# An eight-core hybrid attention and delta-rule layer: reordered weight loads, scan tiles handed over in halves, and a regrouped output chain

### Which function is being tuned?

```python
z = h @ w_in                                    # h = rms_norm(x)
aq, ak, av, dqkv, db, da, dz, gate_logits = split(z)
y_att = sliding_window_sink_attention(aq, ak, av, attn_sinks)
dqkv = silu(causal_short_conv(dqkv, conv_w))
o = gated_delta_rule(l2_normalize(dq), l2_normalize(dk), dv, g, beta)   # g, beta from da, db
o = o * rsqrt(mean(o * o, axis=-1) + EPS)
y_dn = o * dn_norm_w * silu(dz)
gates = sigmoid(gate_logits + b_gate)
merged = g_att * (y_att @ w_branch_attn) + g_dn * (y_dn @ w_branch_delta)
x = x + merged @ w_out
x = x + square(relu(rms_norm(x, norm_mlp_w) @ w_mlp_up)) @ w_mlp_down
return rms_norm(x, final_norm_w)
```

### What does the change do?

- Own slots 13 to 22 stand earlier in the queue, ahead of the last window blocks; slots 23 to 27 and the bias rows no longer stand behind the wait for the last convolution, only the load of `x_own` still does.
- Two places of the ring are now made of two halves of 0.5 MB each, a half of `v` and a half of `tt`, each loaded by its own DMA. The places of the scan come one at a time, when one block of the scan has read them (slots 33, 36, 37, 39, and two at 40), where before they came as three at slot 35 and three at slot 39. The ring still ends with 19 places.
- `params` and `w_bd` are packed in front of `x_t` and come with its first of four loads, not by loads of their own on two queues.
- On TensorE one own slot goes ahead of the transposes of key pairs, and one part of a window block ahead of the attention scores; the small beta and decay products wait for their weights later.
- In the chain from `o` to `y`, VectorE begins when the first of the two groups of products is done; the two steps on ScalarE between (a logarithm and an exponential for the query norm) and one round trip to VectorE give way to one formula on VectorE; and the transposed `y` is copied in two halves, one by ScalarE and one by VectorE, with the first slot of the branch product between.

The products of the MLP are unchanged.

```diff
--- before.py
+++ after.py
@@ tables @@
+HEAD = N_PAR + KT * B32
...
-        (35, (("v", 0), ("tt", 0), ("x", 0))),
-        (39, (("v", 2 * D), ("k", 2 * D), ("tt", 2 * D)))]
+        (33, (("v", 0, "tt", 0),)),
+        (36, (("v", D, "tt", D),)),
+        (37, (("x", 0),)),
+        (39, (("v", 2 * D, "tt", 2 * D),)),
+        (40, (("v", 3 * D, "tt", 3 * D), ("k", 2 * D)))]
...
-for _n, _w in (("x", KT * S), ("k", NH * S), ("v", NB * NH * P), ("raw", RK * D), ("vtmp", 2 * S),
+for _n, _w in (("par", N_PAR), ("wbd", KT * B32), ("x", KT * S), ("k", NH * S), ("v", NB * NH * P), ("raw", RK * D), ("vtmp", 2 * S),
                ("own", KT * P), ("sub", 3 * D), ("arg", 2 * D), ("qt", NH * C), ("att", 2 * S + P),
-               ("zaq", S), ("wbd", KT * B32), ("const", N_CONST), ("dz", S), ("ga", S), ("gd", S), ("x1", S),
-               ("yt", S), ("par", N_PAR), ("small", N_SMALL), ("ring", RING_0 * SLOT)):
...
+        def area(name, off):
+            return (flat if name in MAP else lflat)(name, D, off)
+
         def ring(s):
+
+            if ring_place(s) < RING_0:
+                at_ring = SLOT * ring_place(s)
+                return area("ring", at_ring), area("ring", at_ring + D)
+            name, off, *other = ADDED[ring_place(s) - RING_0]
+            return area(name, off), area(*(other or (name, off + D)))
+
+        def whole(s):
+
             if ring_place(s) < RING_0:
                 return flat("ring", SLOT, SLOT * ring_place(s))
-            name, off = ADDED[ring_place(s) - RING_0]
-            return (flat if name in MAP else lflat)(name, SLOT, off)
+            name, off, *other = ADDED[ring_place(s) - RING_0]
+            return None if other else (flat if name in MAP else lflat)(name, SLOT, off)
...
                         sp.wait_ge(own_mm, done("dq"))
                     elif grown == [5]:
-                        sp.wait_ge(vn_mm, NB)
-                        sp.wait_ge(r_ok, 2)
-                        sp.wait_ge(su_mm, NB)
+                        sp.wait_ge(vn_mm, 2)
                     elif grown == [6]:
-                        sp.wait_ge(vn_mm, 2 * NB)
-                        sp.wait_ge(r_ok, 2 * (NB - 1))
+                        sp.wait_ge(vn_mm, 4)
+                    elif grown == [7]:
+                        sp.wait_ge(su_mm, 4)
+                    elif grown == [8]:
+                        sp.wait_ge(vn_mm, 6)
+                    elif grown == [9]:
+                        sp.wait_ge(vn_mm, 8)
                     elif s >= RING_0:
                         sp.wait_ge(own_mm, s - ring_size(s) + 1)
-                    sp.dma_start(ring(s), w_own[s]).then_inc(own_in[ring_place(s)], 16)
-
-            sp.dma_start(flat("par", N_PAR), params).then_inc(par_in, 16)
+                    if whole(s) is not None:
+                        sp.dma_start(whole(s), w_own[s]).then_inc(own_in[ring_place(s)], 16)
+                    else:
+                        for kk in range(2):
+                            sp.dma_start(ring(s)[kk], w_own[s, :, D * kk:D * kk + D]).then_inc(own_in[ring_place(s)], 16)
+
+            cuts = [0, HEAD + 2 * S, HEAD + 4 * S, HEAD + 6 * S, HEAD + 8 * S]
-                sp.dma_start(xt[:, 2 * i:2 * i + 2, :], x_t[:, 2 * i:2 * i + 2, :]).then_inc(x_in[i], 16)
+                sp.dma_start(arena[:, cuts[i]:cuts[i + 1]], x_t[:, cuts[i]:cuts[i + 1]]).then_inc(x_in[i], 16)
...
-            load_own(13)
+            load_own(13, 14)
             load_kv(14)
-            load_own(14)
+            load_own(15, 16, 17)
             load_kv(15)
-            load_own(*range(15, 23))
+            load_own(*range(18, 23))
+            sp.dma_start(lflat("bias", 3 * S), row_params).then_inc(rows_in, 16)
+            load_own(*range(23, 28))
             sp.wait_ge(conv_ok, N_KV)
             sp.dma_start(x1, x_own).then_inc(rows_in, 16)
-            sp.dma_start(lflat("bias", 3 * S), row_params).then_inc(rows_in, 16)
-            load_own(*range(23, N_SLOTS))
+            load_own(*range(28, N_SLOTS))
...
-            pool.wait_ge(wbd_in, 16)
-            pool.wait_ge(par_in, 16)
+            pool.wait_ge(x_in[0], 16)
...
             kv_block(6)
+            own_slot("aq", 2)
             key_pairs_t()
-            own_slot("aq", 2)
             own_slot("aq", 3)
             grams(1)
             kv_block(7)
             pe.wait_ge(acc_a, ACCS.index("aq") + 1)
             queries_t()
             own_slot("ga", 0)
+            kv_block(8, range(0, 1))
             scores()
-            kv_block(8, range(0, 5))
+            kv_block(8, range(1, 5))
             key_square_rows(1)
             kv_block(8, range(5, KT))
...
-                pe.matmul(ps[64 * half:64 * half + 64, 4, P * c:P * c + P], qT[:, h, :], ST[:, h, :], start=c == 0,
-                          stop=True, skip_group_check=True)
+                m = pe.matmul(ps[64 * half:64 * half + 64, 4, P * c:P * c + P], qT[:, h, :], ST[:, h, :], start=c == 0,
+                              stop=True, skip_group_check=True)
+            m.then_inc(o_mm, 1)
...
-                m = pe.transpose(ps[:, 2, P * c:P * c + P], dz[:, P * c:P * c + P], ident)
-            m.then_inc(ytr_mm, 1)
+                m = pe.transpose(ps[:, 2 + c // 2, P * c:P * c + P], dz[:, P * c:P * c + P], ident)
+                if c % 2:
+                    m.then_inc(ytr_mm, 1)
...
-            half_rows("brd", 0, y_rows, range(4), half_mm)
+            half_rows("brd", 0, y_rows, range(1))
+            pe.wait_ge(y_ok, 2)
+            half_rows("brd", 0, y_rows, range(1, 4), half_mm)
...
-            act.wait_ge(qss_mm, 1)
-            act.activation(lnq, ps[:, 3, 0:4], ACT.Ln, bias=eps_c).then_inc(oa_ok, 1)
-            act.wait_ge(oa_ok, 1)
-            act.activation(a2, lnq, ACT.Exp, scale=-1.0, bias=lnq2_c).then_inc(oa_ok, 1)
             act.wait_ge(oms_ok, 1)
-            act.activation(lms, oss, ACT.Ln, scale=1.0 / 128, bias=eps_c).then_inc(of_ok, 1)
-            act.wait_ge(ot_ok, 1)
+            act.activation(lms, oss, ACT.Ln).then_inc(of_ok, 1)
+            act.wait_ge(of_ok, 1)
             act.activation(lms, lms, ACT.Exp, scale=-0.5, bias=lnq_c).then_inc(of_ok, 1)
             act.wait_ge(ytr_mm, 1)
-            act.activation(zq[:, 0:S], ps[:, 2, :], ACT.Identity, scale=par["dnw"]).then_inc(yt_ok, 1)
+            act.activation(zq[:, 0:256], ps[:, 2, 0:256], ACT.Identity, scale=par["dnw"]).then_inc(yt_ok, 1)
...
+            dve.wait_ge(qss_mm, 1)
+            dve.tensor_scalar(q_eps, ps[:, 3, 0:4], EPS, EPS * EPS, ALU.mult, ALU.add).then_inc(oa_ok, 1)
             dve.wait_ge(o_dve, 1)
+            dve.wait_ge(o_mm, 2)
...
-            dve.wait_ge(oa_ok, 2)
-            dve.tensor_tensor(oss, oss, a2, ALU.mult).then_inc(oms_ok, 1)
-            dve.wait_ge(of_ok, 1)
-            dve.tensor_tensor(lms, lms, lnq, ALU.add).then_inc(ot_ok, 1)
+            dve.wait_ge(oa_ok, 1)
+            dve.scalar_tensor_tensor(out=oss, in0=oss, scalar=1.0 / (P * P), in1=q_eps, op0=ALU.mult, op1=ALU.add).then_inc(oms_ok, 1)
...
+            dve.wait_ge(ytr_mm, 2)
+            dve.tensor_scalar(zq[:, 256:S], ps[:, 3, 256:S], par["dnw"], None, ALU.mult).then_inc(y_ok, 1)
```

More of the change, by code:

```diff
@@ L44 @@
 N_CONST = 0
-for _n, _w in (("tri", P), ("ident", P), ("later", P), ("mask_a", C), ("tri_own", P), ("fold", P),
+for _n, _w in (("tri", P), ("later", P), ("tri_own", P), ("ident", P), ("mask_a", C), ("fold", P),
                ("sum32", 16), ("pick", 4), ("key_mask", P)):
@@ L100 @@
 _at = 0
-for _n, _w in (("x", KT * S), ("k", NH * S), ("v", NB * NH * P), ("raw", RK * D), ("vtmp", 2 * S),
+for _n, _w in (("par", N_PAR), ("wbd", KT * B32), ("x", KT * S), ("k", NH * S), ("v", NB * NH * P), ("raw", RK * D), ("vtmp", 2 * S),
                ("own", KT * P), ("sub", 3 * D), ("arg", 2 * D), ("qt", NH * C), ("att", 2 * S + P),
-               ("zaq", S), ("wbd", KT * B32), ("const", N_CONST), ("dz", S), ("ga", S), ("gd", S), ("x1", S),
-               ("yt", S), ("par", N_PAR), ("small", N_SMALL), ("ring", RING_0 * SLOT)):
+               ("zaq", S), ("const", N_CONST), ("dz", S), ("ga", S), ("gd", S), ("x1", S),
+               ("yt", S), ("small", N_SMALL), ("ring", RING_0 * SLOT)):
     MAP[_n] = _at
@@ L117, with build @@
 LATE_N = _at
-def build(nc, x_t, x_own, w_kv, w_bd, w_own, params, row_params, consts, scr_g, out):
+def build(nc, x_t, x_own, w_kv, w_own, row_params, consts, scr_g, out):
     with ExitStack() as ctx:
@@ L191, in small @@
             return flat("small", n, at_small[0] - n)
-        ones, eps_c, lnq_c, lnq2_c, zero_c = small(P), small(1), small(1), small(1), small(1)
+        ones, eps_c, lnq_c, zero_c = small(P), small(1), small(1), small(1)
         sp_y, sp_t = small(64), small(64)
@@ L199, in build @@
         mx, es, den = small(8), small(8), small(8)
-        ego, lnq, a2, oss, lms = small(4), small(4), small(4), small(4), small(4)
+        ego, q_eps, oss, lms = small(4), small(4), small(4), small(4)
         ssx, rsx = small(2), small(2)
```

(33 more changed lines are left out.)

### What does the profiler show before the change?

How to read it: one execution, slowest core, us unless ns; L and a number is a source line. 1 busy time by engine, 2 the same in 40 slices (tenths; PEclk the granted TensorE clock), 3 DMA queues, 4 the chain that set the end, 5 groups by cost and what they waited for, 6 DMA issues and landing times.

```text
span 315.9 us, 4716 instructions; the slowest of 8 cores (309.8 to 315.9 us)
## 1 busy us (share of the span) xinstructions
PE 290.8 (92%) x1930; PEld 176.4 (56%) x1930; DVE 157.6 (50%) x316; ACT 117.7 (37%) x210; POOL 47.5 (15%) x31
## 2 busy tenths in 40 slices
PE   0799999999999999999996999998979999999992
PEld 0257785865677666666662557777835433333320
DVE  0832735885767999999960014869442200000001
ACT  2935456259676627442453312345210000000001
POOL 2008323231403033000095200001000000000000
PEclk9999999999999999999997899999999999999998
DMA  7997799973691633689988989999599999999980
GB/s 154 322 282 253 206 304 299 298 240 123 166 315 52 199 100 101 201 251 304 330 258 250 340 294 327 328 295 356 197 307 309 338 352 336 347 343 342 349 342 33
DMA packets 14789, 83.27 MB, mean 264 GB/s; under 512 B 2576, under 2 KB 2864, under 8 KB 6448
## 3 DMA queue, kind: packets, MB, share of 16 engines
q1 hardware_dynamic: 12816, 80.03, 78.6%
q10 hardware_dynamic: 1952, 2.94, 3.5%
HBM read 82.69 MB, written 0.28 MB: 263 GB/s over the span
## 4 chain that ended last, share of the span: by engine, by line
PE 45%; DVE 24%; DMA 18%; ACT 9%; issue 3%; SPq 0%; ACTq 0%; DVEq 0%
DMA arena<-w_own 10%; PE ps L452 10%; PE ps L409 8%; DVE arena L1240 6%; PE ps L464 5%; PE ps L816 4%; DVE arena L1360 4%; DMA arena<-scr_g 3%; DVE arena L1363 3%; DVE arena L1280 3%; DMA arena<-w_kv 3%; DMA scr_g<-arena 2%; PE ps L866 2%; PE ps L746 2%; PE ps L736 2%
## 5 line engine op out<-in xcount | busy, mean ns | idle before, releaser
L452 PE MATMUL ps<-arena 128*64 128x512 f32 x328 | 78.1, 603 | 4.2 <-issue 3.0
L409 PE MATMUL ps<-h_hi,w_hi 128*128 128x512 f32 x128 | 53.1, 414 | 1.7 <-DVE w_lo L1212 1.7
L409 PE MATMUL ps<-h_hi,w_lo 128*128 128x512 f32 x128 | 50.5, 395 | 0.0
L409 PE MATMUL ps<-h_lo,w_hi 128*128 128x512 f32 x128 | 50.4, 393 | 0.0
L452 PEld LDWEIGHTS ps<-arena 128*64 128x64 f32 x328 | 22.1, 137 | 44.3 <-issue 40.6
L1240 DVE SCALAR_TENSOR_TENSOR arena<-ps,arena 128x511 f32<-128x511 f32 (+2 forms) x48 | 35.9, 748 | 14.1 <-ACT arena L916 12.8
L365 POOL TENSOR_TENSOR w_lo<-arena,w_hi 128x1024 fp32r<-128x1024 f32 x11 | 26.5, 2405 | 89.4 <-ACT w_hi L904 89.4
L409 PEld LDWEIGHTS ps<-h_hi,w_hi 128*128 128x128 f32 x128 | 24.3, 190 | 16.7 <-issue 7.2
L409 PEld LDWEIGHTS ps<-h_hi,w_lo 128*128 128x128 f32 x128 | 24.3, 190 | 5.5
L409 PEld LDWEIGHTS ps<-h_lo,w_hi 128*128 128x128 f32 x128 | 24.4, 190 | 4.8 <-issue 0.2
L916 ACT ACTIVATE arena<-ps,arena 128x512 f32<-128x512 f32 x16 | 11.0, 685 | 36.8 <-DVE ps L1229 36.8
(11 more groups left out here) (223 smaller groups left out, 397.4 us busy)
## 6 DMA issues: line engine op xcount, KB each, us to landing
arena<-w_own SPq DMA_DIRECT2D x56, 1024.0 KB, 11.8
late<-w_own SPq DMA_DIRECT2D x9, 1024.0 KB, 13.6
arena<-w_kv SPq DMA_DIRECT2D x16, 512.0 KB, 5.5
arena<-x_t SPq DMA_DIRECT2D x4, 512.0 KB, 9.7
arena<-scr_g ACTq DMA_DIRECT2D x4, 512.0 KB, 11.2
late<-row_params SPq DMA_DIRECT2D x1, 768.0 KB, 8.7
arena<-consts ACTq DMA_DIRECT2D x1, 426.0 KB, 6.4
late<-scr_g ACTq DMA_DIRECT2D x1, 256.0 KB, 11.7
```

What stands on the lines that cost most here:

```text
L409: m = pe.matmul(out_ap, lhs[a], rhs[b], start=first and n == 0, stop=last and n == 2)
L452: m = pe.matmul(ps[64 * half:64 * half + 64, ACC_BANK[name], :], lhs(k), w[:, kk, 512 * half:512 * half + 512], start=k == 0, stop=k == to ...
```

### How fast was the old version?

| | |
|---|---|
| time, median of 3 (lowest to highest) | 316.98 us (315.52 to 317.32) |
| the profiled execution's own time, and its span | 317.73 us, 315.9 us |
| spans of cores 0 to 7 | 314.8, 315.0, 315.4, 309.8, 315.9, 310.2, 311.7, 314.2 us |
| granted TensorE clock of cores 0 to 7 | 0.996, 0.985, 0.988, 0.999, 0.985, 0.994, 0.996, 0.984 |
| PE busy, slowest core | 290.8 us (92%) |
| DVE, ACT, POOL busy | 157.6, 117.7, 47.5 us |
| DMA | 83.27 MB, mean 264 GB/s |
| `L452`, a matmul of an own slot, 128x512, x328 | mean 603 ns each as recorded, 8 to a slot |
| `w_own` loads | 65 of 1024 KB |

### What did the forecast say?

TensorE and the weight stream were taken to bind at once; with the stream's holes filled, TensorE's 1.6 + 0.9 = 2.5 us decide: 317.0 - 2.5 = 314.5 us, between 310.5 and 317.0 us.

### What happened to the run time?

The kernel now needs 1.5% more time.

| | before | changed |
|---|---|---|
| time, median of 4 (lowest to highest) | 316.77 us (315.52 to 317.32) | 321.2 us (320.22 to 322.83) |
| ratio, 95% interval | | 1.015 [1.0096, 1.0205] |
| spans of cores 0 to 7 | 314.8, 315.0, 315.4, 309.8, 315.9, 310.2, 311.7, 314.2 us | 315.0, 319.7, 318.8, 316.6, 315.6, 318.4, 314.4, 317.4 us |
| granted TensorE clock, eight cores | 0.984 to 0.999 | 0.978 to 0.983 |
| PE busy, slowest core | 290.8 us | 292.8 us |

The account below looks back on a forecast made before the run.

Parts of the forecast that it names:

- The chain from o to y: TensorE's side, before the 40 slots: the chain gets shorter by 0.70 + 0.25 + 0.33 + 0.35 = 1.6 us.
- The transposes and the copy: End of the chain from o to y: four transposes (0.67 us) and the copy (0.70 us) halved, saving 0.33 and 0.35 us.
- The steps ahead of them: Chain from o to y: first VectorE multiply moved beside the second group of products, 0.70 us; one VectorE step removed, 0.25 us.
- The removed step on VectorE: Chain from o to y: the step between logarithm and exponential (0.17 us) goes, about 0.25 us with its hand-overs.
- The first load and the slots put into gaps: TensorE's side: packed first load and slots put into gaps gain another 0.9 us, an estimate that no profile row carries.
- The stream's side: Weight loads: filling 5.0 us of standstill gives 3 to 4 us, enough that the last slot keeps ahead of TensorE.
- its two holes: Weight stream: slots 23 to 27 fill the first, 1.8 us; a scan place returned earlier fills about the second, 3.2 us.
- the stop of TensorE near 168 us: Mid-slot stop of 3 us without a wait explaining it, at clock 0.87; could lengthen or, as on other cores, shorten.
- the way to the other side: Denser stream lengthens the stop near 168 us or the low clock, 3 us beyond the gain: about 318.5 us; slower 0.09.

### Why was the prediction wrong?

The prediction said 314.5 us, faster, and the kernel took 321.2 us. The main cause is one part of the change: own slots 23 to 27 and the bias rows were issued before the queue's wait for the last convolution instead of behind it. With them in flight TensorE stands still in the middle of an own slot for 4.0 to 6.5 us instead of 0.4 to 3.0 us, and it goes on 2.2 to 2.7 us after its next block of instructions has begun to move, which comes late. With these loads put back behind the wait the changed kernel took 316.01 us, ratio 0.9969 [0.9935, 1.0004]; with these loads alone moved ahead the kernel before took 320.99 us, ratio 1.0118 [1.0091, 1.0145].

**The sum, from the slowest core of before to the slowest one changed.** All terms are differences of starts in the two chains: up to the stop -0.51 us; the stop +3.45 us (3.00 to 6.45); from there to the scan +0.58 us (26.14 to 26.72), where the first query slot took 5.41 us at the lower clock level instead of 4.84 us; the scan +0.01 us; from its last products to the first branch product -1.56 us; the 40 slots behind it +1.81 us (76.33 to 78.14). Together +3.78 us, and the spans differ by 3.8 us.

**The chain from o to y.** Predicted: 1.6 us less. It was 1.56 us less, but the match is in part luck, as two terms missed and cancelled. The transposes and the copy were each taken as halved, 0.68 us together; they went from 0.67 to 0.45 us and from 0.70 to 0.48 us, and from the first transpose to the first branch product the time fell from 1.44 to 1.01 us, by 0.43 us. The steps ahead of them were put at 0.95 us and gave 1.21 us (4.22 to 3.01 us from the first multiply on the chain to the last). The removed step on VectorE was put at 0.25 us, but it had also made VectorE wait for a logarithm on ScalarE:

```profile
230.50 0.31 ACT arena L1171
```

Without it VectorE goes from its short step to the next long multiply in 0.17 us (233.18 to 233.35 us) instead of 0.70 us (230.30 to 231.00 us), 0.53 us less. The remaining 0.08 us went the other way, ahead of the first multiply.

**The first load and the slots put into gaps.** Predicted: 0.9 us, without a row for it. On the slowest cores the changed kernel was 0.51 us ahead at 167 us. The sign was right and the size too large there.

**The stream's side.** The stream is the row of weight loads. Predicted: its two holes of 1.8 and 3.2 us are filled and the last slot lands earlier. The second was closed by giving the scan's places back one by one: the DMA share at 220 to 228 us went from 0.60 to 0.98. With only the loads moved ahead in the kernel before, the hole did not close but came later, with a share of 0.27 at 228 to 232 us. The first was not, for a reason that could have been read from the kernel: the ring of places was full, and places come free only as TensorE multiplies slots (the issuing queue waited 52.7 us in all for own slots to be multiplied, 47.8 us before). Issuing slots earlier emptied the queue earlier, and the share fell to 0.56 and 0.47 at 148 to 164 us. Then TensorE's stop kept places occupied, and the share fell to 0.70 and 0.54 at 180 to 196 us. TensorE could begin the last slot at 311.93 us instead of 308.16 us; the 40 slots waited for weights 2.0 us instead of 0.5 us. That is 1.5 us of the +1.81 us of the sum.

**The step that failed.** The sum left the stop of TensorE near 168 us as it was, a term of nothing, and it grew by 3.45 us. The prediction saw this stop and named its growth as the way to the other side, with a chance of 0.09 for slower. It gave 318.5 us for it, though a stop that grows by 3 us more than the gain makes 317.0 + 3.0 = 320.0 us; 321.2 us were measured. It took the stop as an accident that could go either way. But the stop stood at the same matmul on all eight cores, in a window where the change put 0.75 MB and three slots more in flight; it was a wait with a cause, and the change acted on this cause. Two readings of the kernel before pointed to it: the view of the DMA queues, where on the eight cores a block of instructions begins to move 2.3 to 3.8 us before the stop ends, and the issues of the queue, where nothing was issued from 158.1 to 164.0 us, just when TensorE runs through small matmuls, 64 of them in 1.13 us, and uses up its instructions fast. The convolution's wait, which looked like a loss of the stream, kept weights out of the way of the instructions. The hole in the stream and the short stop belonged together.

**The clock.** Before, the granted clock at 172 to 180 us was 1.00 on cores 0, 3, 5 and 6 and 0.63 to 0.87 on the others. Changed, it was 0.50 to 0.64 on all eight, behind stops of 4.0 us and more. With the loads put back it was 1.00 on all eight, behind stops of 1.5 us at most. The length of the stop does not settle it alone: before, core 0 stopped for 3.0 us and stayed at 1.00, core 7 stopped for 1.7 us and fell to 0.87. Three of the four cores at full clock before (3, 5 and 6) were also the ones that ended at 309.8 to 311.7 us. Changed they ended at 314.4 to 318.4 us.

**What the stop does not explain.** With the loads put back the changed kernel gains only 0.3% on the kernel before, though the shorter chain and the shorter stop would let TensorE gain more. On its slowest core the 40 slots begin 5.9 us earlier than before and the last slot lands 2.0 us earlier; TensorE waits 3.6 us for weights in them, 0.5 us before. But the stream as a whole is not what runs late there. These are windows of the slowest cores (the last three columns are clock, DMA share and GB/s), first of the kernel before, where the last slot lands at 308.12 us, then of the changed kernel with the loads put back, where it lands at 306.08 us:

```profile
304.00:308.00 4.00, 3.63 (x18) 0.80 (x14) 0.00 (x0) 0.00 (x0) 0.00 (x0) 1.00 0.76 322
```

```profile
300.00:304.00 4.00, 2.49 (x12) 0.68 (x12) 0.00 (x0) 0.00 (x0) 0.00 (x0) 1.00 0.37 158
304.00:308.00 4.00, 3.47 (x16) 0.77 (x12) 0.00 (x0) 0.00 (x0) 0.00 (x0) 1.00 0.02 10
```

Most of the 16 DMA engines have nothing left to do while the last packets still arrive; a share of 0.02 is less than one engine. Added up from 290 us to the start of the last slot, the missing share comes to an estimated 1.6 to 2.9 us on the four cores of before whose last slot waits for weights, to 2.7 to 4.3 us on all eight cores of the changed kernel, and to 2.4 to 5.0 us on all eight with the loads put back. In the kernel before with only the loads moved ahead it is 1.8 to 2.4 us on the cores that wait, so another part of the change seems to bring this uneven end; which one was not tried. A change of this kernel has to move TensorE and the end of the stream, and the end is set by the DMA engines that finish last. That the earlier slots 13 to 17 do no good was shown beside the stop only: with them back in their old places the changed kernel took 320.89 us.

The Trainium skill, in the page "Runtime: NRT & Kernel Launch", section "Instruction fetch mechanics", says that an engine's sequencer fetches its instructions in blocks of 16 KiB over a DMA queue of its own while it executes the block at hand, and that the cost is "mostly hidden". The size agrees with the trace: 15 blocks and 0.25 MB are 17 KB each. Hidden it was not here: TensorE stopped for up to 6.5 us at one block. The page "DMA: Bandwidth & Descriptors", section "Queues, rings and completion order", says that a DMA engine takes turns between its queues packet by packet, by which a block would have to wait for little. The trace shows 1.24 MB of weights moved from 163 to 171 us without the block; when it was asked for is not in the trace, so how the two go together stays open.

### What carries over to other kernels?

Instructions travel over the same DMA engines as data. Where an engine stops at a fixed instruction with no wait to explain it, look for an instruction block in the DMA view just before it goes on, and try holding large loads back while a run of small instructions is executed. An idle stretch of the stream is no gain to be had before two things are known: whether there is a free place to load into, and what else uses the DMA engines in it. A mean share of the DMA engines also hides the last of them: at the end of a stream look at short windows.

### What did the runs show of the hardware?

- With weight loads in flight TensorE stopped for 4.0 to 6.5 us on all eight cores and went on 2.2 to 2.7 us after its next block of instructions had begun to move; with these loads held back it stopped for 0.9 to 1.5 us.
- TensorE stopped when it had executed about two blocks' worth of its matmuls and weight loads (517 and 518 of them, at 257 to a block) since the last block began.
- The length of the stop did not follow the bytes that were issued ahead: with 0.75 MB less it was still 3.7 to 6.4 us.
- A load of the decays in about 1,000 packets of some 250 bytes goes over the DMA engines in the same microseconds, and the same weight loads delay it too. It landed 8.4 to 11.7 us after its issue in the kernel before, 13.6 to 23.5 us in the changed kernel, and 6.5 to 8.7 us with the weight loads put back, where the block began within 0.7 us of the load's last packet on all eight cores. Between 163 and 167 us the DMA engines of core 1 of the changed kernel moved only 83 GB/s, with slots already issued and 870 of these packets. Whether this load holds the block back was not tried.
